# Other places in GpSimd's stream for 48 HBM-to-HBM transfers that prepare the FFN weights

## The diff under test

The list and its order stay, and so do all 48 transfers. What moves is which place in GpSimd's stream starts which number: proj starts 8 (before 12), two in each group of four ring stores; SSD 18 (before 14), one or two in each of its 12 rounds (before two in each of the first seven); GLA 7 (before 5), from its round 1 on (before from round 13); out 10 (before 12); the FFN the last 5 as before.

```diff
@@ pool_proj
-                        if t:
-                            weight_sum(e, K.BEGIN["proj"] + ring - 2 - (ring - 1) // 4)
+                        if t in (1, 3):
+                            weight_sum(e, K.BEGIN["proj"] + ring // 2 - 1)
@@
-    K.BEGIN = {"proj": 0, "ssd": 12, "gla": 26, "out": 31, "ffn": 43}
+    K.BEGIN = {"proj": 0, "ssd": 8, "gla": 26, "out": 33, "ffn": 43}
@@ pool_ssd
-            if r < 7:
-                for i in range(2):
-                    weight_sum(e, K.BEGIN["ssd"] + 2 * r + i)
+            weight_sum(e, K.BEGIN["ssd"] + r + r // 2 + r % 2)
+            if r % 2 == 0:
+                weight_sum(e, K.BEGIN["ssd"] + r + r // 2 + 1)
@@ pool_gla
-            if r % 6 == 1 and 13 <= r < 42:
-                weight_sum(e, K.BEGIN["gla"] + r // 6 - 2)
+            if r % 6 == 1 and r < 42:
+                weight_sum(e, K.BEGIN["gla"] + r // 6)
@@ pool_out
-        for m in range(5):
+        for m in range(3):
             e.wait_ge(*sout.pe[("wo", 1, m), 0])
             K.weight_sum(e, K.BEGIN["out"] + 7 + m)
```

## The program it belongs to

```python
def first_block(x, c, ctx, ...):          # 1024 tokens of 1024, and 256 of context
    m_lat = split(silu(c) @ w_mod + b_mod, 6)
    h_lat = modulate(rms_norm(x_lat, norm_mix_pre), m_lat[0], m_lat[1])
    h_ctx = modulate(rms_norm(x_ctx, norm_mix_pre), m_ctx[0], m_ctx[1])
    y_ctx, y_lat = hybrid_mixer(h_ctx, h_lat, ...)      # h @ w_in, GLA scan, SSD scan, o @ w_out
    x_lat = x_lat + m_lat[2] * rms_norm(y_lat, norm_mix_post)
    f_lat = swiglu(modulate(rms_norm(x_lat, norm_ffn_pre), m_lat[3], m_lat[4]), w_gate, w_up, w_down)
    return x_lat + m_lat[5] * rms_norm(f_lat, norm_ffn_post)

def swiglu(h, w_gate, w_up, w_down):      # D_FF = 2816
    return (silu(h @ w_gate) * (h @ w_up)) @ w_down
```

## Where the time went without the edit

| what | value |
|---|---|
| time before, median of 3 | 3322.37 us (3321.93 to 3326.67) |
| the profiled execution: its time, its span | 3321.93 us, 3320.1 us |
| TensorE busy | 3200.2 us (96%) |
| VectorE, ScalarE, GpSimd busy | 1834.5, 1453.4, 286.3 us |
| queue of GpSimd's transfers (q0) | 114.77 MB, 11.6% of 16 engines' span |
| issue to landing, median, `stage<-in_wi` (512 KB), whole span | 4.2 us |
| issue to landing, median, `tu_scratch<-in_wu` (1,024 KB), 180 to 760 us | 10.5 us |

### Its profile

How to read it: one execution, slowest core, us unless ns; L and a number is a source line. 1 busy time by engine, 2 the same in 40 slices (tenths; PEclk the granted TensorE clock), 3 DMA queues, 4 the chain that set the end, 5 groups by cost and what they waited for, 6 DMA issues and landing times.

```text
span 3320.1 us, 48553 instructions
## 1 busy us (share of the span) xinstructions
PE 3200.2 (96%) x19763; PEld 2624.6 (79%) x19763; DVE 1834.5 (55%) x2872; ACT 1453.4 (44%) x2610; POOL 286.3 (9%) x350
## 2 busy tenths in 40 slices
PE   6899988898999999999999999999999999999999
PEld 6676656788899889889755589999998555688887
DVE  6767576557585767555454653444434646534433
ACT  4532455556454646344345542342343455423322
POOL 1000233510000000000210000000101200000001
PEclk8999989999999999999999999999999999999999
DMA  7555546486554556433100122432432001134323
GB/s 256 167 197 188 152 158 193 116 219 212 182 175 144 175 169 206 136 127 121 65 1 14 45 65 92 144 115 90 150 121 85 1 7 52 51 96 135 103 92 114
DMA packets 133421, 409.30 MB, mean 123 GB/s; under 512 B 15744, under 2 KB 17168, under 8 KB 129232
## 3 DMA queue, kind: packets, MB, share of 16 engines
q1 hardware_dynamic: 108800, 287.17, 26.9%
q0 software_dynamic: 22864, 114.77, 11.6%
q10 hardware_dynamic: 1536, 4.26, 0.3%
HBM read 379.93 MB, written 72.35 MB: 136 GB/s over the span
## 4 chain that ended last, share of the span: by engine, by line
PE 86%; DVE 7%; ACT 3%; DMA 2%; issue 1%; POOL 0%; DVEq 0%; SPq 0%; ACTq 0%; POOLq 0%
PE psum L153 85%; DVE mixer L182 2%; DVE mixer L192 1%; PE psum L156 1%; DVE junk L196 1%; DMA stage<-in_wi 1%; DVE wlo L182 1%; DVE arena L182 1%; DMA stage<-in_wm 1%; ACT whi L170 1%; DMA hold<-in_wq 0%; ACT arena L161 0%; ACT mixer L161 0%; ACT region L170 0%; DVE region L182 0%
## 5 line engine op out<-in xcount | busy, mean ns | idle before, releaser
L153 PE MATMUL psum<-region,whi 128*128 128x260 f32 (+2 forms) x8672 | 1828.3, 309 | 15.6 <-DVE region L182 12.3
L153 PEld LDWEIGHTS psum<-region,whi 128*128 128x128 f32 x8672 | 1395.9, 187 | 115.7 <-DVE region L182 16.9
L153 PE MATMUL psum<-region,wlo 128*128 128x260 f32 (+2 forms) x4336 | 1334.6, 308 | 0.0
L182 DVE TENSOR_TENSOR wlo<-stage,whi 128x1024 fp32r<-128x1024 f32 (+1 forms) x584 | 543.5, 938 | 573.6 <-ACT whi L170 569.4
L153 PEld LDWEIGHTS psum<-region,wlo 128*128 128x128 f32 x4336 | 813.2, 188 | 46.6
L170 ACT CAST whi<-stage 128x1024 fp32r<-128x1024 f32 (+1 forms) x584 | 466.0, 820 | 216.6 <-PE psum L153 156.3
L161 ACT ACTIVATE arena<-psum 128x512 f32<-128x512 f32 (+4 forms) x390 | 175.6, 450 | 651.5 <-PE psum L153 648.1
L170 ACT COPY arena<-psum 128x256 f32<-128x256 f32 (+7 forms) x477 | 201.1, 425 | 512.5 <-PE psum L153 505.6
L153 PE MATMUL psum<-arena 128*128 128x512 f32 (+11 forms) x1072 | 382.6, 480 | 1.9 <-ACT arena L161 1.4
L182 DVE TENSOR_TENSOR arena<-arena 128x256 f32<-128x256 f32 (+8 forms) x503 | 274.6, 565 | 147.4 <-ACT arena L161 138.0
L153 PEld LDWEIGHTS psum<-arena 128*128 128x128 f32 (+5 forms) x1072 | 166.8, 182 | 129.6 <-issue 102.7
(11 more groups left out here) (173 smaller groups left out, 2925.1 us busy)
## 6 DMA issues: line engine op xcount, KB each, us to landing
stage<-in_w SPq DMA_DIRECT2D x144, 512.0 KB, 3.5
stage<-in_wi SPq DMA_DIRECT2D x55, 512.0 KB, 4.2
stage<-in_wo SPq DMA_DIRECT2D x48, 512.0 KB, 3.8
stage<-in_wm SPq DMA_DIRECT2D x42, 512.0 KB, 3.6
stage<-tg_scratch SPq DMA_DIRECT2D x66, 256.0 KB, 2.9
stage<-tu_scratch SPq DMA_DIRECT2D x66, 256.0 KB, 3.1
stage<-in_wg SPq DMA_DIRECT2D x49, 256.0 KB, 2.9
stage<-in_wu SPq DMA_DIRECT2D x49, 256.0 KB, 3.0
```

Source lines behind the costliest of these rows:

```text
L153: return Issued(self, self.e and self.e.matmul(out, w, x, start=start, stop=stop, skip_group_check=True))
L182: return Issued(self, e and e.tensor_tensor(out, a, b, op))
```

## Forecast, written ahead of the run

TensorE was taken to bound the kernel, so only its idle time could move. Minus 2.5, minus 1, plus 1 gave about 2.5 us less: 3320 us, within 0.2%, range 3310 to 3329.

## Timing with the edit

Run time went up by 0.55%.

The changed kernel took 3344.21 us (median; 3341.77 to 3345.14) against 3323.35 us beside it: a ratio of 1.0055, 95% interval 1.0044 to 1.0067. It is slower by 18 us by the ratio (21 us by the medians). The profiled execution took 3339.88 us, its span is 3338.1 us, 18.0 us more than before. Single executions scatter: over all 33 on record of the changed kernel the median is 3342.16 us (3336.55 to 3348.21), which is 14.8 us above the median of the 25 executions of the kernel before beside the experiments (3327.41 us, 3322.69 to 3331.21).

The account below looks back on a forecast made before the run.

Parts of the forecast that it names:

- the second ring stores and the start of SSD: At the second group of ring stores and SSD's start, fewer adding transfers stand before GpSimd's work: perhaps 1 us gained.
- The step that failed: SSD's rounds 7 to 11 and GLA's loads: seven transfers start there, number 24 waits little or not; 1 us charged.
- The strongest other side: Number 24 waits, delaying GpSimd's last store; GLA's loads land late, TensorE idles some 10 us: 3331 us; slower had 0.16.
- the predicted relief: In proj, fewer copies ahead of a weight load 7.2 us too long: 2 to 3 us of TensorE's idle return.
- The output projection with two transfers fewer: In the output projection two fewer transfers run, but TensorE is nearly full there: no gain.

## Looking back

### Why the prediction was wrong: the seam of SSD and GLA was charged 1 us, and six adding transfers meet there

The prediction said that TensorE bounds the kernel, that a little DMA contention goes away: 2.5 us in proj, 1 us at the second ring stores and the start of SSD, and that 1 us is lost at the end of SSD: about 3320 us, within 0.2% of before. The kernel became 0.55% slower (1.0044 to 1.0067), 3344 us.

**The main cause.** Six adding HBM-to-HBM transfers of 1,024 KB, numbers 22 to 27 of the list, now start between 553 and 579 us, five of them within 9 us, where SSD ends and GLA begins. They hold the DMA engines, so that the load of the interval sums of GLA's second half (`hold<-i_scratch`, 896 KB) takes 22.6 us to landing instead of 6.8 us. TensorE waits 7.2 us for it, and 2.0 us for a late store to `y_scratch`; then the granted clock is 0.66 on average from 600 to 610 us, where it was 1.00. Put into the kernel before with proj and early SSD nearly as they were, this cluster costs 14.1 us (ratio 1.0044, 1.0029 to 1.0059). With the six started later in GLA the changed kernel is within 0.1% of the kernel before by the median (1.0009, 1.0000 to 1.0019).

The stretch of the seam itself shows the same within single executions. From the last store to `y_scratch` to GpSimd's second copy in GLA it took 45.4 us before, 56.8 us in the changed kernel and 56.5 us with the cluster alone. With the six later, small, or as copies it took 45.7, 45.4 and 45.9 us. So the cluster costs some 11.4 us there: 9.3 us are the two waits, and the other 2.1 us are left for the lower clock behind them.

**What of the cluster costs.** It is the work that they give to the DMA engines, not GpSimd's instruction stream: with the same six instructions but an eighth of their bytes at the same places the ratio is 1.0012 (1.0002 to 1.0021). And it is the adding: as plain copies of the same size in the same places they cost nothing that can be told (1.0008, 0.9999 to 1.0018).

**The step that failed** was the price of the seam: 1 us was charged, and the cluster there cost 11.4 us by the trace and 14.1 us by the run that has it alone. The step asked one question, whether number 24 of the list, which must wait for a copy to land, would hold up GpSimd, and answered it by the 13 us between the copy's start and its own. That answer was right: GpSimd did not stand still for it, and it was idle, waiting for ScalarE, for 0.41 us just before it issued its last store. What was not done was to add up how long the DMA engines are held. The trace of before had the price. Windows around single transfers: first, before the change, an adding one of 1,024 KB (587 to 601 us); then, in the kernel with the six as copies, a plain one of 768 KB (same window):

```profile
q0 software_dynamic: 144, 1.05, 40.0%
...
tu_scratch<-in_wu POOLq DMA_DIRECT2D x1, 1024.0 KB, 8.8
```

```profile
q0 software_dynamic: 32, 0.79, 15.2%
...
tg_scratch<-in_wg POOLq DMA_DIRECT2D x1, 768.0 KB, 4.7
```

40.0% of 14 us is 5.6 us of all 16 engines for 1.05 MB; 15.2% is 2.1 us for 0.79 MB. (The trace of before has two plain ones of that size from 617 to 640 us: 20.2% of 23 us, 2.3 us each.) Per MB that is 5.3 us against 2.7 us: adding costs twice a copy. At this price, as an estimate, six of them are 34 us of DMA work and the five within 9 us are 28 us. The queue measured 34.1 us from 553 to 604 us for the six, one plain copy and three small stores, so the estimate is a little high. GLA's loads (1,024 KB from `y_scratch`, 1,024 KB and 896 KB for the second half, 1,536 KB of weights) share the engines with that.

The slack that was there could be read as well. Before, the load was issued at 573.3 us and landed at 580.1 us, and TensorE came to its first use at 589.63 us:

```profile
589.63 0.61 PE L153 MATMUL psum<-hold 128*128 128x128 f32 x4
```

That is 9.5 us of slack. The changed kernel comes to this use 7.2 us later (596.86 us), but issues the load 8.1 us later and has it land 15.8 us slower: 9.5 and 7.2 less 23.9 are minus 7.2, the stall. The prediction called TensorE fed in that stretch, and it was, but only as long as these loads arrive.

**Two queues, one set of engines.** The load is SyncE's, the adding transfers are GpSimd's, and yet the one slows the other threefold (6.8 to 22.6 us). The Trainium skill, "DMA: Bandwidth & Descriptors", section "SWDGE vs HWDGE vs iDMA", says that both kinds of queue feed the same 16 engines, each of which goes round its queues. The trace agrees with shared engines: GpSimd's queue took 66.9% of them from 553 to 604 us, and SyncE's load, in flight from 581 to 604 us, took 22.6 us. With that queue at 40.0% (the six as copies) the same load took 11.5 us.

**The strongest other side was named in part.** The prediction's text had a wait of number 24, GLA's loads landing late, 10 us idle and 3331 us. The late loads came, and TensorE stood idle 9.3 us, so the size of this rival's idle time was nearly right. The reason given for it (GpSimd held up) was wrong: GpSimd did not wait, the DMA engines were held. A slower outcome had a chance of only 0.16. The rival also left out the lower clock after the stall and the losses outside the seam, below.

**What was right.** In proj the predicted relief came, somewhat smaller. With the second of three copies gone, the weight load that had taken 11.39 us takes 6.2 us (issued at 256.31 us) and is no longer on the chain, and TensorE is busy 1.6 us more from 220 to 340 us (2 to 3 were expected). In all four kernels with the changed proj it is busy 112.7 to 113.5 us there, in the two with the old one 111.1 and 111.8 us. The relief is not the same in each execution: with the six small, a weight load is on the chain there again, with 9.28 us. The 1 us expected at the start of SSD did not come: at 417 us the kernel was 1.0 us ahead in all, no more than proj had given, and 0.4 us of that it had when the list began. The stores that GpSimd waits for before SSD did land earlier (it goes on at 393.58 us, before at 401.59 us), but TensorE gained nothing from it that these times show. The output projection with two transfers fewer gave nothing that can be seen, as forecast.

**The rest of the loss.** From 417 to 500 us the changed kernel loses 4.4 us. Its chain holds a 12.35 us wait for the landing of `g_scratch<-stage`, a store of gate values in SSD's preparation, which is not on the chain before. The list starts there with four adding transfers (from 433.64 us), where the kernel before had four copies. In the three kernels that keep this head and start the six later, make them small or make them copies, the chain has the same wait (14.55, 14.53 and 11.76 us), and all three stay 2 to 4.5 us above the kernel before. From the first matmul after SSD's preparation (417 us) to the first store to `y_scratch` (500 us) the way takes 80.5 to 83.4 us in the four kernels with the changed head. With the old head it takes 78.4 us (the kernel before) and 74.7 us (the cluster alone), although these two run the same instructions there. So the loss goes with the head, but its size is uncertain by some 4 us. It fits the same cause in small, adding transfers beside a store that is needed soon; it was not isolated by a run of its own, and the intervals of two of the three reach down to no difference.

The 1.4 us between the first and the last store to `y_scratch` also go with the changed places in SSD: all four kernels that have them are 1.1 to 1.6 us longer there, and the one with the cluster alone is not. Their cause stays open. The 1.8 us behind the seam are within the scatter of single executions: the other four changed kernels differ from before by minus 2.9 to plus 2.9 us there.

### What to carry to other kernels

Price background DMA by the time for which it holds the engines, one kind at a time, and not by the gap between two starts. An adding transfer is another kind than a copy. When such work is moved, list for each new place the stores and loads that land within the next 20 us, and how long before its use each one lands now: that slack is what the work may take. An even spread of the starts is not an even spread of the load. Here the dearest place of those tried was the one just ahead of a stage's first loads.

### What the runs showed of the hardware

- An adding HBM-to-HBM transfer of 1,024 KB holds the 16 DMA engines for 5.6 us and lands, alone, in 8.8 us. A plain one of 768 KB holds them for 2.1 us and lands in 4.7 us. The Trainium skill, "DMA: Bandwidth & Descriptors", section "Anatomy of one DMA", fits GpSimd's transfers by 2.0 us and the bytes over 436,000 per us. The estimates by it are 3.8 us for the plain one, where the trace has 4.7 us, and 4.4 us for the adding one, where the trace has 8.8 us, twice that; the measurement decides.
- The cluster put a 256 KB store's landing from 4.7 us (median of two before) to 19.5 us, and a 1,024 KB load from `y_scratch` from 8.8 us to 37.3 us. The last had slack enough: TensorE never waited for it.
- While TensorE stood idle for 7.2 us (596.86 to 604.07 us) the granted clock went from 1.00 to 0.50, and it was 1.00 again from 608 us; before, without the stall, it was 1.00 from 600 to 610 us.
- The adding transfer of 1,024 KB went in 144 packets for 1.05 MB, the plain one of 768 KB in 32 for 0.79 MB.
